# A decoder layer on eight cores: two small loads issued by ScalarE's queue instead of SyncE's

### Which function is being tuned?

```python
def hybrid_mixer(xn, mem_n, ...):
    proj = xn @ w_in
    q_a, k_a, v_a, c_h, c_b, c_c, q_m = jnp.split(proj, SPLIT_POINTS, axis=-1)
    ...  # q and k normed per head
    attn_out = sliding_window_attention(q_a, k_a, v_a, attn_sinks)
    conv_out = short_gated_conv(c_h, c_b, c_c, conv_w, conv_b)
    mem_out = memory_cross_attention(q_m, mem_n, w_mem_kv, mem_q_norm, mem_k_norm)
    merged = jnp.concatenate([rms_norm(attn_out, out_norm_attn),
                              rms_norm(conv_out, out_norm_conv),
                              rms_norm(mem_out, out_norm_mem)], axis=-1)
    return merged @ w_out

def swiglu_ffn(xn, w_gate, w_up, w_down):
    return (jax.nn.silu(xn @ w_gate) * (xn @ w_up)) @ w_down

x = x + hybrid_mixer(rms_norm(x, norm_mix[l]), rms_norm(mem, norm_mem[l]), ...)
x = x + swiglu_ffn(rms_norm(x, norm_ffn[l]), w_gate[l], w_up[l], w_down[l])
```

### What does the change do?

The load of slot 1's first half of x and the load of the table `cols` are taken out of SyncE's program and put at the head of ScalarE's, ahead of the load of its table of functions. SyncE's first load is then chunk 0 of the first piece. Semaphores, waits and the order of everything else stay.

```diff
--- before.py
+++ after.py
@@ -490,8 +490,6 @@
                 def load_mem(i):
                     sp.dma_start(m.mem[:, i, :], d["mem"][i]).then_inc(s.mem_in[i], 16)
 
-                load_x(1, 0)
-                sp.dma_start(m.cols[:, :], d["cols"]).then_inc(s.cols_in, 16)
                 load_chunk(0)
                 load_chunk(1)
                 load_x(2, 0)
@@ -1267,6 +1265,9 @@
                         wait_used(act, down_piece(p - 1))
                     act.activation(m.wsh[:, part, :], m.ws[:, part, :], ACT.Copy).then_inc(s.wsh_ready, 1)
 
+                first_half = slice(0, D // 2)
+                act.dma_start(m.y[:, 0, first_half], d["x"][1][:, first_half]).then_inc(s.x_in[1][0], 16)
+                act.dma_start(m.cols[:, :], d["cols"]).then_inc(s.cols_in, 16)
                 act.preload_act_table_set(ACT_SET)
                 act.wait_ge(s.cols_in, 16)
                 high_x("x1a", own(1))
```

### Where does the old version spend its time?

How to read it: one execution, slowest core, us unless ns; L and a number is a source line. 1 busy time by engine, 2 the same in 40 slices (tenths; PEclk the granted TensorE clock), 3 DMA queues, 4 the chain that set the end, 5 groups by cost and what they waited for, 6 DMA issues and landing times.

```text
span 300.1 us, 5170 instructions; the slowest of 8 cores (299.5 to 300.1 us)
## 1 busy us (share of the span) xinstructions
PE 295.4 (98%) x1988; PEld 263.7 (88%) x1988; DVE 246.9 (82%) x362; ACT 199.2 (66%) x346; POOL 24.0 (8%) x68
## 2 busy tenths in 40 slices
PE   8999999999999999999999999999999999999995
PEld 8688887899777888999999999999999999999994
DVE  1578885999788498899997798979989797979994
ACT  3489988896997968797536647272846565664630
POOL 1000052023212220300000000000000000000000
PEclk9999999999999999999999999999999999999999
DMA  5999993574006269744467493929385765740003
GB/s 101 346 361 328 355 332 143 166 239 156 3 1 205 76 189 280 234 142 122 159 177 246 122 272 97 280 92 261 140 247 175 218 203 170 251 143 0 0 2 140
DMA packets 9096, 53.84 MB, mean 179 GB/s; under 512 B 1136, under 2 KB 1136, under 8 KB 3312
## 3 DMA queue, kind: packets, MB, share of 16 engines
q1 hardware_dynamic: 9072, 53.51, 57.6%
HBM read 52.46 MB, written 1.05 MB: 178 GB/s over the span
## 4 chain that ended last, share of the span: by engine, by line
PE 95%; DMA 3%; SPq 1%; DVE 0%; issue 0%
PE bank L218 28%; PE bank L219 27%; PE bank L220 27%; DMA x_then_y<-in_x 3%; PE bank L530 2%; PE bank L692 2%; PE bank L703 2%; PE bank L580 2%; PE bank L562 2%; PE bank L573 2%; PE bank L717 1%; PE bank L730 1%; PE bank L744 0%; SPq L484 0%; DVE x_then_y L1697 0%; PE bank L657 0%
## 5 line engine op out<-in xcount | busy, mean ns | idle before, releaser
L218 PE MATMUL bank<-y_normed_high,weights_high 128*128 128x256 f32 x288 | 80.9, 281 | 0.0
L219 PE MATMUL bank<-y_normed_low,weights_high 128*128 128x256 f32 x288 | 80.9, 281 | 0.0
L220 PE MATMUL bank<-y_normed_high,weights_low 128*128 128x256 f32 x288 | 80.9, 281 | 0.0
L1436 DVE TENSOR_TENSOR weights_low<-weights_raw,weights_high 128x2048 fp32r<-128x2048 f32 (+1 forms) x33 | 70.6, 2140 | 6.8 <-ACT weights_high L1046 6.7
L1046 ACT ACTIVATE weights_high<-weights_raw 128x2048 fp32r<-128x2048 f32 (+1 forms) x33 | 58.9, 1792 | 1.4 <-PE bank L220 1.4
L218 PEld LDWEIGHTS bank<-y_normed_high,weights_high 128*128 128x128 f32 x288 | 54.2, 188 | 0.9 <-DVE weights_low L1436 0.2
L219 PEld LDWEIGHTS bank<-y_normed_low,weights_high 128*128 128x128 f32 x288 | 54.3, 188 | 0.7
L220 PEld LDWEIGHTS bank<-y_normed_high,weights_low 128*128 128x128 f32 x288 | 54.3, 188 | 0.0
L1243 ACT ACTIVATE gate_and_up<-bank 128x256 f32<-128x256 f32 x18 | 6.9, 384 | 46.9 <-PE bank L220 46.9
L1685 DVE TENSOR_TENSOR w_sums_low<-w_sums,w_sums_high 128x2048 fp32r<-128x2048 f32 (+2 forms) x10 | 20.8, 2078 | 9.4 <-ACT w_sums_high L1268 9.4
L1436 DVE TENSOR_TENSOR weights_low<-weights_raw_more,weights_high 128x2048 fp32r<-128x2048 f32 x10 | 22.9, 2286 | 0.0
(11 more groups left out here) (262 smaller groups left out, 689.1 us busy)
## 6 DMA issues: line engine op xcount, KB each, us to landing
weights_raw<-in_pieces SPq DMA_DIRECT2D x34, 1024.0 KB, 10.5
weights_raw_more<-in_pieces SPq DMA_DIRECT2D x10, 1024.0 KB, 10.4
weights_raw<-in_pieces SPq DMA_DIRECT2D x3, 512.0 KB, 10.6
mask<-in_masks SPq DMA_DIRECT2D x1, 1536.0 KB, 16.7
x_then_y<-in_x SPq DMA_DIRECT2D x4, 256.0 KB, 8.4
mem_rows<-in_mem SPq DMA_DIRECT2D x2, 512.0 KB, 15.5
out<-x_then_y SPq DMA_DIRECT2D x4, 256.0 KB, 2.1
weights_raw<-in_pieces SPq DMA_DIRECT2D x2, 256.0 KB, 6.8
```

The source lines that it names most:

```text
L218: pe.matmul(out, sh, mh, start=start, stop=False)
L219: pe.matmul(out, sh, ml, start=False, stop=False)
L220: return pe.matmul(out, sl, mh, start=False, stop=stop)
L1436: dve.tensor_tensor(raw_and(m.wl, i)[1], rows, rounded, ALU.subtract).then_inc(s.low_ready, 1)
```

### What were the times without the change?

| what | value |
|---|---|
| time, median of 3 runs | 303.93 us (302.27 to 338.86) |
| profiled execution, its own time | 302.0 us |
| its span | 300.1 us (cores 299.5 to 300.1) |
| PE busy | 295.4 us, 98% |
| DVE / ACT / POOL busy | 246.9 / 199.2 / 24.0 us |
| chain that ended last | PE 95%, DMA 3%, SyncE's issuing 1% |
| DMA moved | 53.84 MB, mean 179 GB/s |
| granted TensorE clock | 1.000 on every core |

### What was predicted before the run?

TensorE bounds after the first microseconds, so only the gapless start shifts: x's first half 1 to 1.5 us later, less idles of about 1 us; -1.2 us at best, about +0.5 likely. Likeliest 302.7 us, range 300.6 to 304.9.

### Faster or slower?

New time over old: 1.0152, so slower.

| | before | after |
|---|---|---|
| time, median | 303.34 us (4 runs) | 307.06 us (4 runs, 306.66 to 307.37) |
| ratio, after to before | | 1.0152, 95% interval 1.0126 to 1.0178 |
| span of the profiled execution's slowest core | 300.1 us | 305.0 us (cores 302.5 to 305.0) |
| turn of x's first half starts (slowest core) | 4.21 us | 8.48 us |
| first product of real work starts | 9.09 us | 14.54 us |

The change made the kernel slower, by 1.5%. (One execution of the kernel before took 338.86 us, in a disturbed state of the chip: it stands in the median of 303.34 us, while the ratio leaves it out and compares with the other three, 302.27, 302.75 and 303.93 us.)

What follows compares the result with a forecast made beforehand.

Steps and rivals of the forecast that it cites:

- What the change moves, and what bounds the kernel: Kernel start: 0.9 us of issuing leaves SyncE's queue, ScalarE's is off the path; TensorE bounds, 295.4 of 300.1 us busy.
- The delay of x's first half: On its own queue, sharing 16 engines with the chunks' slower packets, it lands 1 to 1.5 us later, pushing back real work.
- strongest way to be slower: x's first half lands with the chunks, about 8 us; start 4 us later, less 1 us idles, near 305.8 us.
- The warm-up behind it: After the turn of x's first half: 28 warm-up matmuls on TensorE, taken at 3.88 us from 5.08.
- idles of about 1 us that then close: Before the second x tile: about 1 us of TensorE idles that a later start would close, offsetting its delay.
- The gain that was hoped for: Earlier chunk alone gains about 0.1 us; second x tile, turned at 10.63, up to about 1 us earlier; -1.2 us at best.
- The columns: Issued at 1.23 for about 0.4 us; moved to ScalarE, which does nothing with them before 5.39 us, so off the path.

### Why was the prediction wrong?

The prediction was that the time stays within noise, at 302.7 us (300.6 to 304.9), likeliest 0.5 us slower; the kernel took 307.06 us, 1.0152 of the time before (1.0126 to 1.0178), by this ratio some 4.6 us more.

**The main cause.** The load of x's first half (256 KB), which TensorE turns (transposes) before all real work, landed 7.6 us after its issue instead of 3.3 on the slowest core, because the two weight chunks started on the other queue at the same moment. TensorE then stood idle for 4.1 us and ran slower after it.

**What the change moves, and what bounds the kernel: right.** The two issues left SyncE's queue, the chunks were issued 0.9 us earlier, and ScalarE's own issuing cost nothing. TensorE is the bound from the first real product on, so every microsecond by which that start is late stays in the time: the second x tile is turned 4.70 us later (15.33 against 10.63 us), and the span is 4.9 us longer (305.0 against 300.1 us).

**The delay of x's first half: right cause, wrong size.** This is the step that failed. The prediction said that this load, no longer alone at the head of the only queue, would share the 16 DMA engines with the chunks' slow packets, and put that at 1 to 1.5 us, with no sum behind it. TensorE's turn of it started at 8.48 us instead of 4.21 on the slowest core, 4.3 us later, and 2.1 to 4.8 us later over the cores. That it is the start of two queues together, and not ScalarE's queue, is shown from both sides. With the roles exchanged (x's half again first on SyncE's queue, the chunks on ScalarE's) the turn was at 6.6 to 8.4 us and the ratio 1.0136, nearly that of the change. With x's half on ScalarE's queue and the chunks 1 us behind it on the other, the turn was at 4.20 to 4.34 us and the ratio 1.0012. Within one queue the order held: with chunk 0 issued only 0.43 us behind x's half, the turn was at 4.1 to 4.2 us on all eight cores.

The size could have been read better from the bytes. Before the change the DMA had moved 0.35 MB by 4.2 us (280, 213 and 94 GB/s, 0.6 us each), little more than this load and the columns. If the two queues shared evenly, x's half would be in when it, the columns and one chunk have moved, 0.55 MB; if everything issued together lands together, when both chunks have moved too, 0.81 MB. By the rates of the kernel before, that is an estimate of 6.5 and of 7.6 us, so 2.4 to 3.5 us later and not 1 to 1.5. Measured over the cores, it landed at 6.2 to 8.9 us (5.4 to 8.1 us behind its issue, and the chunks 5.5 to 8.1), at 7.7 in the mean. The prediction had this case as its strongest way to be slower, x's half landing with the chunks at about 8 us, for 305.8 us, and gave it far too little weight: a range up to 304.9 left it out. (Its sums do not close either: 4 us less 1 on the 302.0 us it names give 305.0, and the chunks, which it has in by 7.8 us, landed 6.8 us behind issues at 1.70 and 2.16 us, at about 8.5 to 9.)

What is not shown is why packets are slow while two queues start. After the change the engines were busy with the chunks: 71% of their time in 1.8 to 3.4 us, against 19% for x's queue. With the roles exchanged the chunks had moved only 0.02 MB in that window and the engines stood half idle, yet x's half was as late; and a table of 27.5 KB that started beside it was enough to delay it by 0.4 to 1.4 us on five cores. Sharing the engines' time is thus not the whole of it.

**The warm-up behind it: not seen.** Between the turn and the first product TensorE runs 28 warm-up matmuls, and the prediction let them keep their 3.9 us. They took 5.43 us on the slowest core and 5.2 in the mean of the cores, against 3.8 in the mean before. So in the mean of the cores 1.5 us of the delay are this and 3.6 us are the later turn. When a longer first warm-up kept TensorE busy until x's half was in, the same 28 took 3.29 us on all eight cores, and the ratio fell from 1.0152 to 1.0075, which is 2.3 us. That is more than the 1.5 us, as TensorE was then faster than it had been in the kernel before, too. So it is the idle stretch ahead of them (4.1 us on the slowest core) that made them slow, and not the traffic of the DMA, which was as dense in both (a share of 0.95 to 1.13 after the change, 1.00 with TensorE kept busy). The first product is so 5.45 us later (14.54 against 9.09 us), of which 0.75 us come back by the second x tile, since the loads behind are in by then: that is the "idles of about 1 us that then close", which the prediction had right.

**The gain that was hoped for: right that it is small.** An earlier chunk was worth 0.1 us by the prediction. No kernel here that issued chunk 0 earlier was faster; the best of all, with x's half on ScalarE's queue and the chunks at nearly the time of before, took 1.0012 (0.9991 to 1.0032) of it.

**The columns: not weighed.** Alone on ScalarE's queue they cost 0.4% (ratio 1.0040, 1.0028 to 1.0052), as x's half then landed up to 1.4 us later on five cores; placed behind the chunks in the one queue they cost 0.85%, as ScalarE cannot scale x without them and waited for them up to 6.5 us. On the slowest core TensorE then idled for 2.4 us, and its granted clock was 0.68 in 9 to 14 us and 0.64 in 14 to 19 us, where the kernel before has 1.00.

The Trainium skill, page "DMA: Bandwidth & Descriptors", section "Queues, rings and completion order", says that each DMA engine takes the queues it has work for in turn, packet by packet. The late landing of the one load that everything waits for agrees with it (4.3 us), and so does it that both queues moved bytes side by side in one window (0.15 and 0.09 MB in 1.8 to 3.4 us). That would make the exchange of roles change nothing, as measured.

### What carries over to other kernels?

A second queue is no second set of DMA engines: putting the most urgent load on its own queue takes away its place ahead of everything else. Keep what the first work waits for at the head of the same queue as the bulk behind it (0.43 us of lead were enough here), or give it a start of about a microsecond over the other queue. To size such a sharing, add the bytes that will be in flight together and take the time at which the trace before had moved that sum (here 7.6 us, against landings at 6.2 to 8.9); and where a filler of fixed length is ordered behind a load, add what the filler loses when the engine has idled.

### What did the runs show of the hardware?

**TensorE after an idle stretch.** The warm-up matmuls by stretch, in the kernel after the change (core 2): us, PE busy (count), granted clock, DMA share, GB/s.

```profile
9.57:10.50 0.93, 0.93 (x6) 0.50 1.06 416
10.50:11.50 1.00, 1.00 (x6) 0.50 1.21 389
11.50:12.50 1.00, 1.00 (x10) 0.80 0.86 262
12.50:13.50 1.00, 1.00 (x12) 1.00 0.86 246
```

After 4.1 us of idleness the granted clock is 0.50, the lower of its levels (1.2 GHz of 2.4), and six matmuls pass in a microsecond; at 1.00 there are twelve. The same count on the slowest core (core 0):

```profile
9.57:10.50 0.93, 0.93 (x6) 1.00 1.13 388
10.50:11.50 1.00, 1.00 (x7) 1.00 0.95 299
...
12.50:13.50 1.00, 1.00 (x7) 1.00 0.95 352
13.50:14.50 1.00, 1.00 (x9) 1.00 1.07 420
```

Here the clock record says 1.00 all along, and the matmuls come at six to seven in a microsecond for 4 us. The DMA engines were as busy when TensorE had not idled ahead (share 1.00, 295 GB/s), and there twelve came in a microsecond. The count of matmuls tells more than the clock record: a clock of 1.00 over the span does not mean that none were slow. The Trainium skill, page "TensorE: Matmul & The Clock Gate", says in its Part 1, on the clock gate, that the trace's events on the clock have been seen to be unreliable on trn2; these two cores agree.

The length of the idle stretch does not tell how long the slow one lasts: after the change the core that idled for 1.9 us took 5.68 us for the 28 matmuls, and the one that idled for 4.6 us took 4.36 us.

**The first weights come slowly on some cores.** In the kernel with one queue and the columns last, on the slowest core, in 3.4 to 5 us, when x's half had passed and no small packets of the columns were moving:

```profile
DMA packets 34, 0.07 MB, mean 44 GB/s; under 512 B 0, under 2 KB 0, under 8 KB 34
q1 hardware_dynamic: 34, 0.07, 76.4%
```

The engines were busy three quarters of the time and one packet of 2 KB took 0.764 x 16 x 1600 ns / 34 = 575 ns, against 114 ns for x's first half on ScalarE's queue with a start of 1 us. The cores differ: in the kernel before, the rate in 3.4 to 5 us was 43 to 75 GB/s on four cores, whose chunks landed 6.7 to 6.9 us after their issue, and 162 to 176 GB/s on the other four, with 4.5 to 5.0 us. What makes the first microseconds of weights slow, and on which cores, was not tried.
